# A two-layer hybrid decoder on eight cores: where norm sums, transfers and banks stand around the start of each layer

**Profiler page.** One profiled execution on the slowest core, in us unless ns is written; L12 is line 12 of the kernel. 1 busy time (PEld: TensorE's weight loads), 2 busy tenths in 40 slices (PEclk: granted clock), 3 DMA queues, 4 the chain that ended last, 5 costly groups with the idle time before them and its releaser, 6 DMA issues.

```text
span 2047.5 us, 29195 instructions; the slowest of 8 cores (2032.8 to 2047.5 us)
## 1 busy us (share of the span) xinstructions
PE 1968.0 (96%) x10484; PEld 889.2 (43%) x10484; DVE 997.8 (49%) x1437; ACT 629.7 (31%) x1040; POOL 156.1 (8%) x226
## 2 busy tenths in 40 slices
PE   4899999999999999999999999999999999999996
PEld 1444444444444444444444444444444444444442
DVE  7769664444554445432453886444446223133236
ACT  7423672222333102221332258222224110101123
POOL 1000000000220000000220000000012000000011
PEclk9888899999999999999999999999999999999998
DMA  8747541212432124232276674212252220413103
GB/s 226 154 92 132 123 102 33 42 23 40 144 61 44 31 42 74 62 73 42 88 199 120 142 160 84 66 21 42 41 145 42 42 42 5 68 32 52 31 11 165
DMA packets 80107, 160.52 MB, mean 78 GB/s; under 512 B 17632, under 2 KB 50784, under 8 KB 77152
## 3 DMA queue, kind: packets, MB, share of 16 engines
q0 software_dynamic: 22352, 80.19, 23.3%
q1 hardware_dynamic: 55056, 77.41, 12.9%
q10 hardware_dynamic: 2560, 1.05, 0.3%
HBM read 195.68 MB, written 27.39 MB: 109 GB/s over the span
## 4 chain that ended last, share of the span: by engine, by line
PE 86%; DVE 7%; ACT 2%; issue 2%; ACTq 1%; POOL 1%; DMA 0%; DVEq 0%; POOLq 0%
PE ps L924 82%; DVE tmp L1453 2%; PE ps L1083 2%; DVE h L1456 2%; ACTq L1314 1%; PE ps L1063 1%; POOL sq L861 1%; DVE tmp L1677 1%; ACT sq L1285 1%; DVE x L1456 1%; DVE hprev L1453 1%; PE ps L1098 0%; PE ps L1010 0%; ACT stg L1305 0%; DVE gt L1453 0%
## 5 line engine op out<-in xcount | busy, mean ns | idle before, releaser
L924 PE MATMUL ps<-h,slot 128*128 128x512 bf16 x5376 | 1216.9, 383 | 12.8 <-ACT stg L1305 5.3
L924 PEld LDWEIGHTS ps<-h,slot 128*128 128x128 bf16 x5376 | 528.9, 99 | 661.2 <-issue 76.4
L1453 DVE TENSOR_TENSOR actb<-ps,sgf 128x512 bf16<-128x512 f32 x176 | 121.5, 691 | 416.1 <-PE ps L924 396.1
L924 PE MATMUL ps<-actb,slot 128*128 128x512 bf16 x1408 | 305.9, 379 | 0.0
L1435 ACT ACTIVATE sgf<-ps 128x512 f32<-128x512 f32 x176 | 105.0, 597 | 628.3 <-PE ps L924 621.8
L1456 DVE SCALAR_TENSOR_TENSOR acc<-gt,ps 128x512 f32<-128x512 f32 x180 | 123.3, 687 | 238.3 <-PE ps L924 235.2
L1428 ACT ACTIVATE gt<-ps,hb 128x512 f32<-128x512 f32 x192 | 131.1, 687 | 333.0 <-PE ps L924 333.0
L924 PEld LDWEIGHTS ps<-actb,slot 128*128 128x128 bf16 x1408 | 137.8, 98 | 166.1
L867 POOL DMA_DIRECT2D slot<-wts x144 | 76.4, 533 | 1565.4 <-PE ps L924 1430.1
L1453 DVE TENSOR_TENSOR x<-ps,x 128x512 f32<-128x512 f32 x192 | 129.8, 688 | 130.4 <-PE ps L924 130.4
L1285 ACT ACTIVATE sq<-x 128x512 bf16<-128x512 f32 x144 | 85.5, 625 | 124.4 <-DVE x L1456 65.7
(11 more groups left out here) (142 smaller groups left out, 1054.0 us busy)
## 6 DMA issues: line engine op xcount, KB each, us to landing
slot<-wts POOLq DMA_DIRECT2D x150, 512.0 KB, 6.6
x<-xT SPq DMA_DIRECT2D x16, 512.0 KB, 17.3
x<-xT SPq DMA_DIRECT2D x4, 2048.0 KB, 15.4
x_mid<-x SPq DMA_DIRECT2D x4, 2048.0 KB, 8.6
x<-x_mid SPq DMA_DIRECT2D x4, 2048.0 KB, 18.5
outT<-x SPq DMA_DIRECT2D x4, 2048.0 KB, 6.5
uc<-stg SPq DMA_DIRECT2D x64, 64.0 KB, 5.5
hc<-stg SPq DMA_DIRECT2D x32, 128.0 KB, 3.1
```

The lines of the kernel that those rows point to most:

```text
L924: ins = e.matmul(out, lhsT=a, rhs=b, start=k == 0, stop=k == len(pairs) - 1)
L1453: return e.tensor_tensor(out=out, in0=a, in1=b, op=op)
```

**Timings so far.**

| what | value |
| --- | --- |
| median of three runs | 2049.79 us |
| the profiled execution's own time | 2049.47 us |
| its span on the slowest core (core 3) | 2047.5 us; cores 2032.8 to 2047.5 us |
| TensorE matmuls busy | 1968.0 us, 96% |
| VectorE, ScalarE, GpSimd busy | 997.8, 629.7, 156.1 us |
| mean granted clock, cores 3 and 5 | 0.978 and 0.989 |
| core 3, 0 to 60 us: TensorE busy, granted clock | 31.45 us, 1.00 |
| core 3, 60 to 80 us | 15.16 us, 0.87 |
| core 3, 80 to 200 us | all busy, 0.81 |
| core 3, 200 to 260 us | 56.59 us, 0.87 |
| core 5, 80 to 140 us | 51.99 us, 0.92 |
| SyncE's issue of the 32 copies to `k_mid`, from 102.98 us | 20.70 us |

**Task.**

```python
# DEPTH = 2, D_MODEL = 1024, SEQ = 2048, widths of the branches 512, FFN_HIDDEN = 2816
def hybrid_layer(x, ...):
    h = rms_norm(x, norm1)
    z = h @ w_in                      # 1024 -> 5120: u_a | v_b | u_c | gates
    u_a, v_b, u_c = z[..., :512], z[..., 512:1536], z[..., 1536:2048]
    gates = sigmoid(z[..., 2048:] + b_gate)          # 3 x 1024
    y_a = s5_mixer(u_a, ...) @ ssm_w_proj            # complex diagonal SSM, gelu, GLU
    y_b = conv_module(v_b, ...)                      # GLU, causal conv of 31 taps, layer norm, silu, projection
    y_c = pool_mixer(u_c, ...)                       # causal means over 2, 4, 8, 16, projection
    x = x + (gates[0] * y_a + gates[1] * y_b + gates[2] * y_c) @ w_out
    h = rms_norm(x, norm2)
    return x + (silu(h @ w_gate) * (h @ w_up)) @ w_down

def reference(x, ...):
    for l in range(2):
        x = hybrid_layer(x, ...)
    return rms_norm(x, final_norm)
```

**Patch.** In layer 0 the norm sums and the scaling of block 3 stand ahead of block 2's u and of three of four `powers` products; the first conv input rows are sent from the second tile of the conv loop on. KS goes to device memory in four transfers (`k_raw`) and comes back into KM in eight, each shifted by 16 columns, after GpSimd has set KM to zero; the zeros for layer 1's `k_mid` are taken from KM. The u rows of blocks 2 and 3 in layer 0 are issued half by SyncE, half by ScalarE; in layer 1 block 0's are issued by SyncE alone. Layer 1 keeps all eight banks for u and the first pooling block.

```diff
--- before.py
+++ after.py
@@ -199,7 +199,6 @@
     g0 = prep(0, ra)
     step(g0)
     put("x_first")
-    put("k_zero")
     for l in range(NL):
         state["scanned"] = state["sums"] = 0
         if l == 0:
@@ -225,15 +224,16 @@
             squares(3)
             want_tabs(l)
             drain(block("u", l, 1))
-            ub = block("u", l, 2)
-            step(ub, 2)
-            step(g0, 5)
+            step(g0, 1)
             finish(3)
             put("pt_in", l)
             put("x_rest")
+            drain(block("u", l, 2))
+            step(ra)
+            ub = block("u", l, 3)
+            step(ub, 2)
+            step(g0, 4)
             drain(ub)
-            step(ra)
-            drain(block("u", l, 3))
             drain(ra)
             want_tabs(l)
             put("uc_pad", l)
@@ -241,7 +241,9 @@
             for k, whats in enumerate(blocks("p", l, (0, 1))):
                 for what in whats:
                     put(*what)
-                step(g0, 2 if k > 1 else 1)
+                step(g0, 0 if k > 5 else 2 if k > 1 else 1)
+                if k == 1:
+                    put("km_zero")
                 if k == 7:
                     put("banks", (4, 5, 6, 7))
                     sc = ssm(l)
@@ -249,24 +251,22 @@
             for k, whats in enumerate(blocks("c", l, range(NB))):
                 for what in whats:
                     put(*what)
-                step(g0)
                 step(sc, 2)
                 want_tabs(l)
-                if k == 6:
+                if k == 1:
                     drain(g0)
                     put("hc_pad", l)
                     hc_held[0] = False
                     for what in hc:
                         put(*what)
                     hc.clear()
-                if k == 9:
+                if k == 6:
                     put("km_in", l)
             for whats in blocks("p", l, (2, 3)):
                 for what in whats:
                     put(*what)
                 step(sc, 2)
         else:
-            put("banks", (4, 5, 6, 7))
             tab[1] |= {0, 1}
             put("tab_in", l, 0)
             put("tab_in", l, 1)
@@ -280,6 +280,7 @@
             drain(blocks("u", l, (1, 2, 3)))
             put("km_in", l)
             drain(block("p", l, 0))
+            put("banks", (4, 5, 6, 7))
             sc = ssm(l)
             drain(block("p", l, 1))
             for whats in blocks("c", l, range(NB)):
@@ -465,6 +466,7 @@
     d_out = nc.dram_tensor("outT", [128, NB, KT, 512], F32, kind="ExternalOutput").ap()
     s_x = nc.dram_tensor("x_mid", [128, NB, KT, 512], F32, kind="Internal").ap()
     s_k = nc.dram_tensor("k_mid", [128, 8, 4, 128], BF16, kind="Internal").ap()
+    s_k0 = nc.dram_tensor("k_raw", [16, 8, 4, 128], BF16, kind="Internal").ap()
     s_g = nc.dram_tensor("g_mid", [4, 8, 16, 8, 256], BF16, kind="Internal").ap()
     s_tab = nc.dram_tensor("tab_mid", [NL, 4, 128, 2, 4, 256], F32, kind="Internal").ap()
 
@@ -510,7 +512,6 @@
     CV = [at("cv%d" % i, [4, 512], F32, o) for i, o in enumerate((o_rb, o_x + 32768, o_x, o_x + 8192))]
     WC = at("wc", [16, 2, 9, 16], BF16, o_rc)
     W1 = at("w1", [16, 2, 128], BF16, o_rc + 9216)
-    ZT = at("zt", [8, 128], BF16, o_rc)
     HC = at("hc", [16, 2, 260], BF16, o_re)
     MG = [at("mg0", [8, 512], BF16, o_re), at("mg1", [8, 512], BF16, o_re + 8192),
           at("mg2", [8, 512], BF16, o_rc), at("mg3", [8, 512], BF16, o_rc + 8192)]
@@ -635,9 +636,13 @@
             return (4, 5, 6, 3)[b], ("c", 3) if b == 3 else None
         return 2 + b % 2, ("u", 2 + b) if b < 2 else ("c", b - 2)
 
+    def u_split(l, b):
+
+        return b > 0 if l else b > 1
+
     def u_landed(e, l, b):
 
-        for name in "uv"[:1 + l]:
+        for name in "uv"[:1 + u_split(l, b)]:
             e.wait_ge(ds("%s%d_%d" % (name, l, b)).sem, ds("%s%d_%d" % (name, l, b)).at())
 
     def u_row(b, gg, h):
@@ -693,7 +698,7 @@
             t = ds("u%d_%d" % (l, b))
             e.wait_ge(A.sem, A.at("u", l, b, 3))
             for gg in range(8):
-                for h in range(l, 2):
+                for h in range(u_split(l, b), 2):
                     to, of = u_row(b, gg, h)
                     e.dma_start(out=to, in_=of).then_inc(t.sem, t.tick())
 
@@ -760,6 +765,13 @@
 
         def km_in(l):
             t = ds("km")
+            if l == 0:
+                e.wait_ge(ds("k_zero").sem, ds("k_zero").at())
+                e.wait_ge(ds("k_out").sem, ds("k_out").at(0))
+                for s in range(8):
+                    e.dma_start(out=KM[16 * s:16 * s + 16, :, :, 16 * s:128].rearrange("p i j t -> p (i j) t"),
+                                in_=s_k0[:, :, :, 0:128 - 16 * s].rearrange("p i j t -> p (i j) t")).then_inc(t.sem, t.tick(0))
+                return
             e.wait_ge(V.sem, V.at("apply", 2 * l, 3))
             e.wait_ge(P.sem, P.at("in_mats", l, 3, 1))
             e.wait_ge(ds("k_out").sem, ds("k_out").at(l))
@@ -767,12 +779,13 @@
 
         def k_out(l):
             t = ds("k_out")
-            if l:
-                e.wait_ge(ds("km").sem, ds("km").at(0))
-            else:
-                e.wait_ge(ds("k_zero").sem, ds("k_zero").at())
             e.wait_ge(A.sem, A.at("k1", l, 1))
             e.wait_ge(V.sem, V.at("k0", l, 1))
+            if l == 0:
+                for j in range(4):
+                    e.dma_start(out=s_k0[:, :, j], in_=KS[32 * j:32 * j + 16]).then_inc(t.sem, t.tick(0))
+                return
+            e.wait_ge(ds("k_zero").sem, ds("k_zero").at())
             for s in range(8):
                 for j in range(4):
                     e.dma_start(out=s_k[16 * s:16 * s + 16, :, j, 16 * s:128],
@@ -833,7 +846,6 @@
     def gpsimd(e):
         def begin():
             e.dma_start(out=IDENT[:, :], in_=d_ident[:, :]).then_inc(ds("ident").sem, ds("ident").tick())
-            e.memset(ZT[:, :], 0.0).then_inc(G.sem, G.tick("zt"))
 
         def x_first():
             for n in range(4):
@@ -849,11 +861,15 @@
                 t = ds("slot%d" % n)
                 e.dma_start(out=slot(n)[:, :], in_=d_w[LOADS[n][0], LOADS[n][1]]).then_inc(t.sem, t.tick(n))
 
-        def k_zero():
+        def km_zero():
             t = ds("k_zero")
-            e.wait_ge(G.sem, G.at("zt"))
+            e.wait_ge(V.sem, V.at("apply", 0, 3))
+            e.wait_ge(P.sem, P.at("in_mats", 0, 3, 1))
+            e.memset(KM[:, :], 0.0).then_inc(G.sem, G.tick("km_zero"))
+            e.wait_ge(G.sem, G.n)
             for i in range(0, 8, 2):
-                e.dma_start(out=s_k[:, i:i + 2].rearrange("p i j t -> p (i j) t"), in_=ZT[:, :]).then_inc(t.sem, t.tick())
+                e.dma_start(out=s_k[:, i:i + 2].rearrange("p i j t -> p (i j) t"), in_=KM[:, 0:2].rearrange("p i j t -> p (i j) t")
+                            ).then_inc(t.sem, t.tick())
 
         def square(n, b, kt):
             if paired(n, b) and kt % 2:
@@ -891,7 +907,7 @@
                 e.wait_ge(V.sem, V.at("k0", 0, 1))
             e.memset(HC[:, :, :, 0:4], 0.0).then_inc(G.sem, G.tick("hc_pad", l))
 
-        parts = dict(begin=begin, k_zero=k_zero, x_first=x_first, x_rest=x_rest, square=square, load=load, pt_in=pt_in, uc_pad=uc_pad, hc_pad=hc_pad)
+        parts = dict(begin=begin, km_zero=km_zero, x_first=x_first, x_rest=x_rest, square=square, load=load, pt_in=pt_in, uc_pad=uc_pad, hc_pad=hc_pad)
         for what, *at in order:
             if what in parts:
                 parts[what](*at)
@@ -1305,7 +1321,7 @@
             e.activation(out=STG[b][:, m], in_=ps[:, bank("u", l, b, m)], func=AF.Identity).then_inc(A.sem, A.tick("u", l, b, m))
 
         def u_rows(l, b):
-            if l == 0:
+            if not u_split(l, b):
                 return
             t = ds("v%d_%d" % (l, b))
             e.wait_ge(A.sem, A.at("u", l, b, 3))
@@ -1580,8 +1596,6 @@
             cr = CRAW[:, 0, q].unsqueeze(2).to_broadcast([128, 4, 9, 16])
             ci = CRAW[:, 1, q].unsqueeze(2).to_broadcast([128, 4, 9, 16])
             D, x, y, op = ((GA, cr, ci, ALU.add), (GC, ci, cr, ALU.subtract))[ri]
-            if l == 0 and pt == 0 and ri == 0:
-                e.wait_ge(ds("k_zero").sem, ds("k_zero").at())
             e.wait_ge(V.sem, V.n)
             tt(D[:, :], pr, x, ALU.mult).then_inc(V.sem, V.tick())
             tt(GB[:, :], pi, y, ALU.mult).then_inc(V.sem, V.tick())
```

**After the run.** Change in run time: -1.0%.

The changed kernel takes 2030.17 us (median of six runs) against 2049.68 us before, timed beside it, 19.5 us less; the ratio is 0.9895, 95% interval 0.9878 to 0.9912. Runs in which one die ran at a visibly lower clock than the other are left out of all ratios here, and of the medians given for the experiments.

A forecast was written before the change was run, and what follows sets the result against it. The prediction took TensorE to bound the kernel and summed 4.8 us (block 3's wait), 1.2 us (slow restart) and 6 us (layer 1's u) to 12 us, forecasting 2038 us, range 2020 to 2048 us.

The forecast's parts named there:

- the 6 us at layer 0's start: Layer 0's start: TensorE's 4.83 us wait for block 3's normalised input comes back whole, plus 1.2 us of slower matmuls after it.
- the 6 us at layer 1: Layer 1's u: eight banks and block 0 without ScalarE's issues give back 6 us of 7.5 us of TensorE waits.
- The premise that only TensorE's idle time can come back: Whole kernel: TensorE bounds it, so the change can only give back time in which TensorE stands idle.
- the fewer transfers: Kernel array, 20.7 us of SyncE's issuing: beside a TensorE fully busy from 80 to 200 us, so counted as nothing.
- the most uncertain term: Clock of 0.81 from 80 to 200 us: stretch shortened, some 2020 us; begun earlier and lasting as long after, about 2062 us.
- the whole wait of 4.83 us for block 3's input: Layer 0's start: TensorE's wait after two tiles of block 2's u was expected back whole, 4.83 us.
- the slow restart behind it: Layer 0, 40 matmuls after the gap at 0.27 us each against 0.226 before: 1 to 2 us spared, counted as 1.2.
- The second queue for u rows: Rows on two queues: beside a TensorE fully busy from 80 to 200 us, so counted as nothing.

**Why the prediction was right or wrong.**

**The total and the side.** Forecast were 2038 us in a range of 2020 to 2048 us, faster by over 0.5% as the likeliest; measured 2030.17 us against 2049.68 us. The side and the range held, and that was in good part luck: of the 12 us counted, the 6 us at layer 0's start did not come, the 6 us at layer 1 came in part, and the main cause had been put at nothing. The premise that only TensorE's idle time can come back failed too: on the slowest core TensorE stood idle 84.7 us after the change against 79.5 us before, while its matmuls were busy 25 us less, at a clock that was not lowered.

**The main cause: the kernel array's transfers.** The prediction said that the fewer transfers lie beside a TensorE that is fully busy from 80 to 200 us and counted nothing for them. That step failed, and it is the one that decides; the busy TensorE was read on core 3 alone. The kernel before with the transfers changed alone, 4 out and 8 back for 32 out and 1 back, had a ratio of 0.9937 (0.9916 to 0.9959), 13 us less; these transfers are the main cause of the measured gain. SyncE issues its transfers one after the other, 0.64 to 0.67 us each in these rows, so the 32 copies took 20.5 to 21.4 us; the conv input's rows stood behind them, and VectorE waited 9 to 14 us for those to land before it could refill their staging tile, on all cores of a second profile of the kernel before. TensorE ran out of free banks: 9.69 us of wait on the slowest core of that profile, and 48 matmuls behind it at 12.70 us, where 48 at full clock take 10.52 us. 9.7 + 2.2 = 11.9 us, and with the transfers changed alone the gating matmuls behind layer 0's SSM began 11.8 us sooner (at 221.46 instead of 233.28 us, medians of the cores).

With the new places of the SSM steps and of the sending alone, and 32 copies kept, the ratio was 0.9994 and the rows still started at 132 us. So the 32 issues ahead of them held the rows, not the place from which the rows were sent; rows put ahead of 32 copies were not tried. The Trainium skill's page "DMA: Bandwidth & Descriptors", section "Issuing engines are not separate DMA queues", says that the time it takes an engine to initiate a transfer is usually small beside the transfer itself. Here one issue is some 0.65 us and one copy lands 1.8 to 3.0 us after it in the median of its size; small one by one, the issues were the cost as a sum of 32 ahead of rows that another engine needed.

**Why the profile hid it.** The slowest core read as fully busy because its clock was low: six of eight cores were granted 0.81 from about 75 to 237 us, between the two levels of 0.50 (1.2 GHz) and 1.00 (2.4 GHz). Slowed down, TensorE came to the place of the wait when the rows had landed, or 2 to 3 us before (2.05 and 2.63 us of waiting on cores 2 and 6, none on cores 0, 1, 3 and 7). The two cores at full clock, 4 and 5, showed 11.56 and 8.01 us of waiting there, and the prediction had read only core 5's busy time (51.99 of 60 us) and not asked for its reason.

**The low clock.** The prediction named it as the most uncertain term, and held that its stretch might shorten if the gap before it went. That reason was not borne out. The kernel before, unchanged, was profiled again in a later session: the same stop of 4.83 us, the same restart at 0.50, and no core at 0.81 afterwards; its runs there took 2040.35 to 2045.01 us, not 2049.7 us. The kernel after with the old norm order, and so with the stop, showed no 0.81 either. So, counted from the runs without the low clock, 13 us of the measured 19.5 us are the transfers. The other 6.5 us are what the kernel before took longer in the first comparison, where its profile shows the low clock: 2049.7 us, against a median of 2043.1 us in the session of that second profile, while the kernel after took 2027 to 2032 us in both sessions in which it ran. That the low clock made these 6.5 us is likely and not shown. No profile but that first one shows 0.81. In one unprofiled execution of the kernel before in another session (2049.95 us) two cores had a mean granted clock of 0.974 and 0.976, as low as the six slowed cores of the first profile (0.975 to 0.978). What brings the low clock, and whether the kernel after is free of it by its schedule or by chance, stays open.

The Trainium skill's page "TensorE: Matmul & The Clock Gate", section "Seeing it yourself", describes a peak-current limiter that takes a whole die to 13/16 of its clock once three of its cores run dense matmuls, and holds it there while the load lasts. The 0.81 agrees with 13/16. The rest does not: cores 6 and 7 fell while 4 and 5 of the same die stayed at 1.00, the clock came back at 236 or 237 us under load, and from 400 to 1000 us, with TensorE 99% busy on all eight cores, each averages 1.00.

**Block 3's norm sums first.** The prediction counted the whole wait of 4.83 us for block 3's input, and 1.2 us for the slow restart behind it. The wait did go, to 0.29 us, but the time did not move: alone, this order had a ratio of 0.9991 (0.9981 to 1.0002), and without it the rest of the change still had 0.9937. The failed step is that a wait of TensorE that goes is time that comes back. Ahead of the scan VectorE has the same work to do and the rows the same way to go; TensorE got there earlier and waited there, 8.78 us for VectorE's products with the order alone, 5.16 us for ScalarE's evictions in the kernel after. Filling the stop with 20 matmuls that nothing reads showed the same: the restart got 2 us shorter, and waits for VectorE and for u rows to land, 0.56 and 1.87 us on the slowest core, took it back by 93 us.

**Layer 1's banks.** Eight banks at layer 1's u, and its block 0 without ScalarE's issues, were counted with 6 us of 7.5 us of waits; alone they measured 0.9983 (0.9972 to 0.9994), 3.5 us. TensorE did run ahead, 144 matmuls without a stop, and the stretch up to the gating got 5.6 us shorter. The mechanism was right and the size too high: eight transfers that ScalarE issues before an eviction still cost one wait, of 0.7 to 4.0 us over the cores, and of the 5.6 us only 3.5 us reached the end, which was not followed. (Of the 7.5 us, 1.49 us stood for ScalarE's norm factor and not for an eviction.) In the whole change even this gain does not show in the total: its layer 0 reaches the gating 3.2 us later (224.63 us, in a repeat of the kernel after) than with the transfers alone.

**The second queue for u rows.** Sending half of layer 0's later u rows by ScalarE was counted with nothing, and no run speaks against that: with all of them on SyncE's queue the kernel after took 2031.71 us, 0.9938 (0.9921 to 0.9955) of before. The stop of 5 us behind ScalarE's issues was traded for one of 7.29 us at the scan's first matmuls.

**What to carry to other kernels.**

A TensorE at 100% busy with a granted clock under 1.00 is no proof that nothing waits behind it: look at a core of the same run at full clock before a transfer is called free. Count the issues in an in-order queue, not the bytes: 32 small copies at some 0.65 us were worth 13 us because another engine's data stood behind them. And a wait removed upstream is a gain only if the next meeting point moves as well; here waits of 5 to 9 us moved three times, and the time stayed.

**What the runs showed of the hardware that was not expected.**

The granted clock of 0.81 came to six of eight cores about 9 us after a restart (66 to 75 us on core 3), to cores 0 to 3 of one die and 6 and 7 of the other. It held through some 160 us of work: stops of 1.27 and 1.74 us at 207 and 212 us did not end it, and after the second the clock was 0.50 for some 3 us and then 0.81 again. On all six cores it ended at 236 or 237 us, in the middle of busy work. The same kernel in a later session ran the same stretch with no 0.81 on any of the eight cores. It cost the cores less than it seems: layer 0's gating came at 241.94 us in the median of the first session and at 233.28 us in the other, 8.7 us apart, as the low clock and the wait for the rows overlap.
